# Reordering the matmuls within a k-tile of the feed-forward up projection: a two-layer trunk on TensorE

**Profiler page.** The page is one execution under the profiler, slowest core; times in us unless marked ns, Lnnn a source line. Parts: engine busy times, 40 slices in busy tenths (PEclk is TensorE's granted clock), DMA queues, the critical chain, the costliest instruction groups (busy, mean ns, idle before and its releaser), DMA issues. The chain is left out here.

```text
span 2190.7 us, 30401 instructions
## 1 busy us (share of the span) xinstructions
PE 2167.0 (99%) x11978; PEld 1886.1 (86%) x11978; DVE 1236.6 (56%) x1187; ACT 1015.9 (46%) x1097; POOL 18.7 (1%) x22
## 2 busy tenths in 40 slices
PE   9999999999999999999999999999999999999998
PEld 7999888888888888888899999888888888888886
DVE  5556567554554555555645545566545645554555
ACT  5443345543443443444535545564434534443543
POOL 0000000000000000000000000000000000000000
PEclk9999999999999999999999999999999999999999
DMA  8555555555655556655464555555556565556553
GB/s 301 194 173 173 193 173 158 184 197 191 191 187 192 178 192 212 191 191 193 147 196 158 173 172 186 170 160 181 188 194 188 174 210 175 197 192 209 186 192 115
DMA packets 202767, 406.72 MB, mean 186 GB/s; under 512 B 6400, under 2 KB 7744, under 8 KB 202176
## 3 DMA queue, kind: packets, MB, share of 16 engines
q1 hardware_dynamic: 202272, 405.37, 56.2%
q10 hardware_dynamic: 416, 0.23, 0.0%
HBM read 403.47 MB, written 2.10 MB: 185 GB/s over the span
## 5 line engine op out<-in xcount | busy, mean ns | idle before, releaser
L652 DVE TENSOR_TENSOR w_lo<-w_raw,w_hi 128x1024 fp32r<-128x1024 f32 x752 | 914.1, 1225 | 841.1 <-ACT w_hi L357 830.8
L357 ACT ACTIVATE w_hi<-w_raw 128x1024 fp32r<-128x1024 f32 x752 | 789.4, 1059 | 1006.6 <-PE ps L1061 1001.4
L1061 PE MATMUL ps<-act_pair,w_hi 128*128 128x256 f32 (+1 forms) x3968 | 1054.1, 340 | 2.7 <-issue 2.1
L1061 PE MATMUL ps<-act_pair,w_lo 128*128 128x256 f32 x2944 | 829.6, 282 | 0.0
L1061 PEld LDWEIGHTS ps<-act_pair,w_hi 128*128 128x128 f32 x3968 | 681.0, 190 | 94.0 <-issue 3.5
L1061 PEld LDWEIGHTS ps<-act_pair,w_lo 128*128 128x128 f32 x2944 | 559.2, 190 | 0.2
L1061 PE MATMUL ps<-w_hi,hid_hi 128*128 128x512 f32 x1280 | 499.9, 391 | 0.0
L1061 PE MATMUL ps<-w_hi,hid_lo 128*128 128x512 f32 x1280 | 498.1, 389 | 0.0
L1061 PE MATMUL ps<-w_lo,hid_hi 128*128 128x512 f32 x1280 | 498.0, 389 | 0.0
L1061 PEld LDWEIGHTS ps<-w_hi,hid_lo 128*128 128x128 f32 x1280 | 240.2, 188 | 50.3
L1061 PEld LDWEIGHTS ps<-w_hi,hid_hi 128*128 128x128 f32 x1280 | 240.3, 188 | 49.5
(11 more groups left out here) (106 smaller groups left out, 557.2 us busy)
## 6 DMA issues: line engine op xcount, KB each, us to landing
w_raw<-in_ffn_w_dram SPq DMA_DIRECT2D x256, 1024.0 KB, 5.2
w_raw<-in_sb_w_in_dram SPq DMA_DIRECT2D x48, 1024.0 KB, 5.2
w_raw<-in_ab_w_in_dram SPq DMA_DIRECT2D x39, 1024.0 KB, 5.1
w_raw<-in_ab_w_out_dram SPq DMA_DIRECT2D x16, 1024.0 KB, 5.1
w_raw<-in_sb_w_out_dram SPq DMA_DIRECT2D x16, 1024.0 KB, 5.1
gpost<-in_norm_post_mix_dram SPq DMA_DIRECT2D x2, 1024.0 KB, 7.0
gpost<-in_norm_post_ffn_dram SPq DMA_DIRECT2D x2, 1024.0 KB, 6.9
out_dram<-x_sb SPq DMA_DIRECT2D x3, 512.0 KB, 2.7
```

The costliest lines, as they stand in the source:

```text
L357: nc.scalar.activation(w_hi[:, t % RING, :, :], w_raw[:, t // 2, h:h + 2, :], ACT.Copy).then_inc(hi_ready, 1)
L652: nc.vector.tensor_tensor(w_lo[:, t % RING, :, :], w_raw[:, t // 2, h:h + 2, :], w_hi[:, t % RING, :, :].bitcast(F32), ALU.subtract).then_ ...
L1061: return nc.tensor.matmul(dst, lhsT, rhs, start=start, stop=stop, skip_group_check=True)
```

**Old kernel.**

| what | before |
|---|---|
| time, median of 3 runs (range) | 2190.88 us (2189.43 to 2191.47) |
| profiled execution: time / span | 2192.58 us / 2190.7 us |
| TensorE (PE) busy | 2167.0 us, 99% of the span, 11978 matmuls |
| weight loads (PEld) busy | 1886.1 us, 86% |
| VectorE busy | 1236.6 us, 56% |
| ScalarE busy | 1015.9 us, 46% |
| granted TensorE clock | 0.996 of full speed |

**Task.**

```
DFF = 4 * D_MODEL                      # 8192
def squared_relu_mlp(h, w1, w2):
    return jnp.square(jax.nn.relu(h @ w1)) @ w2
for layer in range(DEPTH):             # 2
    h = rmsnorm(x, norm_pre_mix[layer])
    y = (gmlp_dilated_layer if layer % 2 == 0 else stick_breaking_layer)(h, ...)
    x = x + rmsnorm(y, norm_post_mix[layer])
    h = rmsnorm(x, norm_pre_ffn[layer])
    y = squared_relu_mlp(h, ffn_w1[layer], ffn_w2[layer])
    x = x + rmsnorm(y, norm_post_ffn[layer])
```

**Change tried.** In `tick_pairs`, each k-tile issues its four 512-column matmuls first (one for each block of 128 features, each into a bank of its own), and then the four 256-column matmuls with `w_lo`, in the same order of banks. The number, the operands and the shapes of the matmuls are the same.

```diff
                 for i in range(2):
                     kt = 2 * s + i
                     for f in range(4):
-                        bank, cols = 4 * par + f, slice(f * P, (f + 1) * P)
-                        mm(ps[:, bank, :], w_hi[:, slot, i, cols], act_pair[:, kt, :, :], kt == 0, False)
-                        last = mm(ps[:, bank, 0:T], w_lo[:, slot, i, cols], hi[:, kt, :], False, kt == KT - 1)
+                        mm(ps[:, 4 * par + f, :], w_hi[:, slot, i, f * P:(f + 1) * P], act_pair[:, kt, :, :],
+                           kt == 0, False)
+                    for f in range(4):
+                        last = mm(ps[:, 4 * par + f, 0:T], w_lo[:, slot, i, f * P:(f + 1) * P], hi[:, kt, :],
+                                  False, kt == KT - 1)
                 last.then_inc(pe_ticks, 1)
```

**After the run.** The kernel needs nearly the same time, 0.23% less.

| | before | with the change |
|---|---|---|
| time, median of 18 runs each (range) | 2191.01 us (2189.33 to 2192.82) | 2186.18 us (2184.54 to 2187.61) |
| ratio (95% interval) | | 0.9977 (0.9970 to 0.9984) |
| span of the profiled execution | 2190.7 us | 2184.3 us |
| granted TensorE clock | 0.996 | 0.998 |

The kernel became faster by 4.8 us, 0.22%. The forecast gain was 11.5 us. The time lies within the range that was given, 2176 to 2192 us, but the gain is less than half of the forecast one.

The account below looks back on a forecast made before the run. TensorE was taken to set the time, with weight loads, ScalarE and VectorE hidden behind it. One term, 3 x 8 ns x 480 = 11.5 us, taken from 2190.9 gave 2179.4, about 2180 us; range 2176 to 2192 us, 8 times in 10.

Parts of the forecast that it names:

- The place and the direction: Up units, 480 k-tiles: TensorE sets the time, and 512 columns in turn with 256 cost some 8 ns more.
- The failing step: Up units: one turn in a k-tile instead of four saves 3 x 8 ns x 480 = 11.5 us.
- A term that was put at nothing: 256-column matmuls in the up units: no dearer in turn (282 ns) than after another 256 (285 ns), so nothing entered.
- a fixed cost for each turn: Up units: each turn from 256 to 512 columns costs some 8 ns; one is left in a k-tile of four.
- The main rival: Up units: the 8 ns belong to reading act_pair in two halves of 256; time stays 2191 us (within 0.2%: chance 0.26).
- The way to a slower end: Up units: four 256-column matmuls can't hide their loads, 10 ns on three per k-tile, 2205 us (slower by over 0.2%: 0.12).
- A support of the failing step: Two small groups of 512-column matmuls: 399 ns with soft_lo, right after 256-column ones; 394 ns with soft_hi, not behind those.

**Why the prediction was wrong.**

What came out: the kernel went from 2191.0 to 2186.2 us, and the forecast was 2180 us. The stated range, 2176 to 2192 us, holds the time, as it reached up to no change at all; the gain is 4.8 us where 11.5 us were forecast. The main cause of the gain is the new order of the two lengths of matmul in the 30 up units of the changed kind: their sum fell from 678.3 to 673.4 us, while the kernel stayed at 2190.97 us when the lengths kept alternating and only the banks of the 256-column matmuls were moved. Why it is less than half of the forecast can be counted out. All distances below are means from a matmul's start to the next one's; a turn is a change from 256 to 512 columns.

- *The place and the direction were right.* TensorE sets the time there, and the 512-column matmuls were slowed by the 256-column ones among them. With all matmuls of these units widened to 512 columns, in the old order, they started 226.7 ns apart instead of 236.4 ns.
- *The failing step: that three of four 512-column matmuls in a k-tile would get rid of 8 ns each, because each then follows one of its own length.* They lost 236.36 - 232.22 = 4.14 ns in the mean of all four, 1920 x 4.14 ns = 7.9 us instead of 11.5 us. A turn does not slow the next matmul alone. With eight 512-column matmuls in a row and then eight of 256, the distances behind the turn are 233.2, 235.6, 228.3, 232.3 and 230.8 ns, and 226.7 ns only from the sixth on. A row of four, as in the change, ends before the pace is back.
- *A term that was put at nothing: what the 256-column matmuls give back.* The prediction took them to be no dearer in turn than in a row, from mean durations of 282 and 285 ns, and entered nothing, though these figures lie 3 ns apart. (Neither is quite what it was taken for: the 282 ns are a mean over 1920 matmuls in turn and 1024 in a row, and of the 2048 matmuls at 285 ns only 256 are in the first feed-forward units, the others in the mixers.) They had been cheaper: 116.9 ns in turn with 512 columns, against 120.0 ns in a row. With the change they take 118.5 ns, and 1920 x 1.6 ns = 3.1 us go back. So 7.9 - 3.1 = 4.8 us are left, as measured. The mean of the recorded durations, whose ends are modelled, is 282 ns before and after and does not show this loss.
- *The model behind both, a fixed cost for each turn, fell.* With 4, 2, 1 and a half turn in a k-tile (matmuls of one length in runs of one, two, four and eight), the k-tile takes 1413, 1393, 1403 and 1396 ns. Over two uniform streams, 346.8 ns a pair, that is some 7, 3, 16 and 18 ns for each turn. Runs of two, with twice the turns of the change, came to 2181.55 us and so gained twice as much. There the 512-column matmuls are still slow (233.1 ns), but the 256-column ones all lie close behind a 512 and take 115.2 ns.
- *The main rival, that reading the two halves of `act_pair` costs the 8 ns,* was wrong: the kernel with all these matmuls widened reads them in every one, at 226.7 ns.
- *The way to a slower end, that 256-column matmuls in a row with weights of their own cannot hide their loads,* did not happen; its 10 ns came from no row. With the change they take 118.5 ns, and in rows of eight they settle at 120.0 ns, as where a load in three repeats the one before.

A support of the failing step was misread, too. To show that the 8 ns come with the change of length, the prediction named two small groups of 512-column matmuls: those with `soft_lo`, right after 256-column ones, at 399 ns, and those with `soft_hi`, said not to follow such a run, at 394 ns. The trace of the kernel before shows otherwise (x3 in a row is one matmul of 512 columns and two of 256):

```profile
1168.97 0.28 PE L1061 MATMUL ps<-act_pair,w_lo 128*128 128x256 f32 x1
1169.09 0.64 PE L1061 MATMUL ps<-soft_hi,sum_mats 128*128 128x512 f32 x3
1169.57 0.40 PE L1061 MATMUL ps<-soft_lo,sum_mats 128*128 128x512 f32 x1
```

Six of the eight with `soft_hi` come right behind a long row of 256-column matmuls and are recorded at 396 ns; the other two come behind 512-column ones, at 389 ns. Those with `soft_lo` all follow one matmul of 512 and two of 256 columns, and yet they take 400 ns in the six cases and 396 ns in the two. So a change of length did cost something here, as was forecast, but the cost hung on more than the last neighbour already in the trace of the kernel before.

One page of the Trainium skill bears on this, "TensorE: Matmul & The Clock Gate", section "Back-to-back issue gap". For the isolated gap of a warm matmul (one at the full clock) of N columns it gives N / 2.4 + 2.5 ns, by which an estimate is 215.8 ns for 512 and 109.2 ns for 256 columns. For a stream of weight loads and matmuls it gives about 131 ns for 512 columns. The trace agrees with neither: in this kernel, where each matmul loads its own weights, uniform streams measure 226.7 and 120.0 ns, and the order matters; the measurement decides.

What stays open is what inside TensorE makes the pace depend on the last few lengths. Moving the banks left the time as it was (2190.97 us). Whether a load repeats the weights before it makes no difference: 512-column matmuls start 226.7 ns apart where none does, in the kernel with all of them widened, and 226.8 ns apart in the down units, where one load in three does. In the kernel before, the distances are 120, 236, 113, 233, 117, 241 ns, over and over, to within one nanosecond. That is three pairs, while a k-tile has four, so the pattern does not follow the place in the k-tile. It speaks for a fixed interplay of loads and streams, but no run here takes the loads away, so that is only argued.

**What to carry to other kernels.**

Where TensorE is the bottleneck and matmuls of two lengths take turns, try several orders on the chip and take the distances of starts, of both lengths, as the measure: what one length gains, the other may give back. Don't take a difference between two uniform streams as the price of one neighbour; here it took five matmuls of 512 columns until the pace of the uniform stream was reached. Two matmuls of each length at a time would have been the better order here: 2181.55 us, against 2186.18 us with four.

**What was not expected of the hardware.**

A 512-column matmul at the full clock takes 13 ns more than half of what it takes at half the clock. With the 256-column matmuls left out of the changed units, TensorE waited 2.19 us for VectorE, and soon after the granted clock fell. The view of stretches, with the granted clock (1.00 and 0.54) behind the engines' busy times, for a stretch before and one after that wait, and the timeline from two successive matmuls of the second stretch on:

```profile
398.30:399.90 1.60, 1.60 (x8) 1.05 (x6) 0.15 (x1) 1.57 (x3) 0.00 (x0) 1.00 0.93 353
403.90:406.20 2.30, 2.30 (x7) 1.77 (x7) 1.62 (x2) 0.51 (x1) 0.00 (x0) 0.54 0.70 180
...
403.68 1.48 PE L1061 MATMUL ps<-act_pair,w_hi 128*128 128x512 f32 x3
...
404.11 2.43 PE L1061 MATMUL ps<-act_pair,w_hi 128*128 128x512 f32 x6
```

At 0.54 of the clock in the mean, nearly all of it at the lower of the two levels (1.2 GHz), matmuls start 404.11 - 403.68 = 0.43 us apart. In the trace, kept to the nanosecond, that is 426.7 ns in the mean, of which half is 213.3 ns; at the full 2.4 GHz they take 227 ns.

A 256-column matmul behind one of 512 columns can be cheaper than in a uniform stream of its length: behind a row of eight it takes 113 ns against 120 ns, and in turn with 512 columns one by one it takes 113, 117 or 120 ns.
